# First loads in order of need on one queue, VectorE takes the first 19 low halves, first norm on columns

## What was changed

SyncE issues every load of the start in one order: the first part of the columns, three units, the two constants needed first, three units, x in two halves between further units, and the rest of columns and constants after unit 19 or 20. VectorE makes the low halves of units 0 to 18, GpSimd those from 19 on. The modulation groups use banks 3, 4, 5 and 3. The squares are summed token by token into one column each (a slice of the squares as the stationary side, one column moving), root and reciprocal are taken on 128x4, and four transposes spread the result into bank 7, from where VectorE reads it. Lambda, recurrence constants and sink values are made after the norm, and TensorE's steps are interleaved.

```diff
+EARLY = 19
+ADA_BANK = [3, 4, 5, 3]
@@ sync
-                sp.dma_start(cols[:, :], ins["cols"]).then_inc(columns_loaded, 16)
-                for u in range(RING):
-                    sp.dma_start(whole(ring, u), stream[u]).then_inc(loaded[u], 16)
+                load_columns(0, COLS["final_g"], first_columns_loaded)
+                for u in range(3):
+                    load(u)
+                load_consts(CONSTS["swap"], CONSTS["swa"], ident_loaded)
+                for u in range(3, 6):
+                    load(u)
+                load_x(0)
+                load(6)
+                load(7)
+                load_x(1)
+                for u in range(8, EARLY + 1):
+                    load(u)
+                load_columns(COLS["final_g"], N_COLS, columns_loaded)
+                load_consts(0, CONSTS["swap"], consts_loaded)
+                load(EARLY + 1)
+                load_consts(CONSTS["swa"], N_CONSTS, consts_loaded)
+                for u in range(EARLY + 2, 4 * RING):
+                    load(u)
@@ tensor
+                def squares_by_token(st, part):
+                    for k in part:
+                        pe.wait_ge(*when(st, "sq", k))
+                        for i in range(4):
+                            mm = pe.matmul(banks[6][:, i:i + 1], sq2(k)[:, P * i:P * (i + 1)], mean_of[:, 0:1],
+                                           start=(k == 0 and i == 0), stop=(k == KD - 1), skip_group_check=True)
...
+                def spread_both(st):
+                    claim(7)
+                    pe.wait_ge(*when(st, "scale"))
+                    for i in range(4):
+                        mm = pe.transpose(banks[7][:, P * i:P * (i + 1)], var[:, 8 + i:9 + i].broadcast_to([P, P]),
+                                          const("ident", P))
...
-                for g in range(4):
-                    ada_products(0, g, UNITS["ada0a"] + 4 * g)
-                    if g == 0:
-                        pe.wait_ge(consts_loaded, 16)
-                    ada_turn(0, g)
-                    if g == 1:
-                        stats_both("n0")
+                first_ada(0)
+                first_ada(1, [0])
+                pe.wait_ge(ident_loaded, 16)
+                ada_turn(0, 0, ADA_BANK[0])
+                first_ada(1, [1])
+                squares_by_token("n0", range(4))
+                first_ada(1, [2, 3])
+                squares_by_token("n0", range(4, KD))
+                first_ada(2, [0])
+                ada_turn(0, 1, ADA_BANK[1])
+                first_ada(2, [1, 2, 3])
+                spread_both("n0")
+                first_ada(3, [0])
+                ada_turn(0, 2, ADA_BANK[2])
+                first_ada(3, [1, 2, 3])
+                ada_turn(0, 3, ADA_BANK[3])
@@ vector
+                def early_low(u0, u1):
+                    for u in range(u0, u1):
+                        dve.wait_ge(unit_high, u + 1)
+                        dve.tensor_tensor(whole(ring_low, u), whole(ring, u), whole(ring_high, u).bitcast(fp32),
+                                          ALU.subtract).then_inc(unit_ready, 1)
...
+                early_low(0, 7)
+                modulations(0, 0)
+                early_low(7, 10)
+                dve.wait_ge(*when("n0", "stats"))
+                dve.tensor_scalar(var[:, 0:4], banks[6][:, 0:4], 0.0, EPS_RMS, ALU.max, ALU.add
+                                  ).then_inc(*mark(dve_done, "n0", "var"))
+                modulations(0, 1)
+                early_low(10, 12)
+                dve.wait_ge(*when("n0", "root"))
+                dve.reciprocal(var[:, 8:12], var[:, 4:8]).then_inc(*mark(dve_done, "n0", "scale"))
+                early_low(12, 14)
+                modulations(0, 2)
+                gains_of(0, 0, 0, 4)
+                early_low(14, 17)
+                dve.wait_ge(*when("n0", "scale_row"))
+                def rest_of_gains():
+                    early_low(17, 18)
+                    modulations(0, 3)
+                    gains_of(0, 0, 4, KD)
+                    early_low(18, EARLY)
+                scaled_both("n0", 0, 0, 0, rows=banks[7], midway=rest_of_gains)
...
-                modulations(0, 0)
-                modulations(0, 1)
-                norm_both("n0")
-                invert(0)
-                invert(1)
-                modulations(0, 2)
-                modulations(0, 3)
-                gains_of(0, 0)
-                scaled_both("n0", 0, 0, 0)
@@ gpsimd
-                with pool.Fori(0, N_UNITS // RING) as r:
+                pool.wait_ge(unit_ready, EARLY)
+                for u in range(EARLY, 4 * RING):
+                    low_part(0, u)
+                with pool.Fori(4, N_UNITS // RING) as r:
```

More of the change, by code:

```diff
@@ L205, in write_program @@
         loaded = [sem(f"unit_loaded_{s}") for s in range(RING)]
+        first_columns_loaded = sem("first_columns_loaded")
+        ident_loaded = sem("ident_loaded")
         unit_high = sem("unit_high")
@@ L210, in write_program @@
         consts_loaded = sem("consts_loaded")
-        x_loaded = sem("x_loaded")
+        x_loaded = [sem("first_x_loaded"), sem("second_x_loaded")]
         bias_loaded = sem("bias_loaded")
@@ L510, in _, with load, load_columns, load_consts @@
             def _(sp):
-                sp.dma_start(cols[:, :], ins["cols"]).then_inc(columns_loaded, 16)
                 stream = ins["units"]
-                for u in range(RING):
-                    sp.dma_start(whole(ring, u), stream[u]).then_inc(loaded[u], 16)
+                def load(u):
+                    if u >= RING:
+                        sp.wait_ge(unit_used, u + 1 - RING)
+                    sp.dma_start(whole(ring, u), stream[u]).then_inc(loaded[u % RING], 16)
+                def load_columns(c0, c1, semaphore):
+                    sp.dma_start(cols[:, c0:c1], ins["cols"][:, c0:c1]).then_inc(semaphore, 16)
+                def load_consts(c0, c1, semaphore):
+                    sp.dma_start(consts[:, c0:c1], ins["consts"][:, c0:c1]).then_inc(semaphore, 16)
+                def load_x(half):
+                    a = KD * T * half
+                    sp.dma_start(xt[:, a:a + KD * T], ins["x"][:, a:a + KD * T]).then_inc(x_loaded[half], 16)
+                load_columns(0, COLS["final_g"], first_columns_loaded)
[16 more added lines that the diff above has]
+                    load(u)
                 rounds = N_UNITS // RING
-                with sp.Fori(1, rounds) as r:
+                with sp.Fori(4, rounds) as r:
                     for s in range(RING):
@@ L522, in _ @@
                 for u in range(rounds * RING, N_UNITS):
-                    sp.wait_ge(unit_used, u + 1 - RING)
-                    sp.dma_start(whole(ring, u), stream[u]).then_inc(loaded[u % RING], 16)
+                    load(u)
                 for k in range(KD):
@@ L636, in tokens, with ada_products @@
                     return lambda k, t: (hi(k, s, n)[:, P * t:P * (t + 1)], lo(k, s, n)[:, P * t:P * (t + 1)])
-                def ada_products(l, g, u, part=range(4)):
+                def ada_products(l, g, u, part=range(4), b=7):
                     if 0 in part:
-                        claim(7)
+                        claim(b)
                     for e in part:
@@ L647, in ada_products @@
                             c4 = cond4[:, 4 * k:4 * k + P]
-                            one = pe.matmul(banks[7][:, :], c4, w[0], start=(k == 0), stop=False)
-                            mm = pe.matmul(banks[7][:, :], c4, w[1], start=False, stop=(k == KD - 1))
+                            one = pe.matmul(banks[b][:, :], c4, w[0], start=(k == 0), stop=False)
+                            mm = pe.matmul(banks[b][:, :], c4, w[1], start=False, stop=(k == KD - 1))
                             release(one)
@@ L653, in ada_products, with ada_turn @@
                         mm.then_inc(*mark(proj_ready, "ada", l, g))
-                        reader[7] = ("ada_rows", l, g)
-                def ada_turn(l, g):
+                        reader[b] = ("ada_rows", l, g)
+                def ada_turn(l, g, b=7):
                     pe.wait_ge(*when("ada_rows", l, g))
                     for t in range(4):
-                        mm = pe.transpose(banks[7][:, 4 * t:4 * t + 4], ada_rows[0:4, P * t:P * (t + 1)],
+                        mm = pe.transpose(banks[b][:, 4 * t:4 * t + 4], ada_rows[0:4, P * t:P * (t + 1)],
                                           const("ident", P)[0:4, 0:4])
                     mm.then_inc(*mark(proj_ready, "ada_cols", l, g))
-                    reader[7] = ("ada_colsread", l, g)
+                    reader[b] = ("ada_colsread", l, g)
+                def squares_by_token(st, part):
[4 more added lines that the diff above has]
+                                           start=(k == 0 and i == 0), stop=(k == KD - 1), skip_group_check=True)
+                        if k == KD - 1:
+                            mm.then_inc(*mark(stats_ready, st, "stats"))
+                            reader[6] = (st, "statsread")
```

(111 more changed lines are left out.)

## The computation

```python
mod_x = jnp.split((jax.nn.silu(c) @ ada_w[layer] + ada_b[layer])[:, None, :], 6, axis=-1)
mod_c = jnp.split(jax.nn.silu(c_ctx) @ ada_w[layer] + ada_b[layer], 6, axis=-1)
h_x = modulate(rmsnorm(x, norm_g[layer, 0]), mod_x[0], mod_x[1])      # h * (1 + scale) + shift
h_c = modulate(rmsnorm(ctx, norm_g[layer, 0]), mod_c[0], mod_c[1])
... = h_x @ w_in, h_c @ w_in
```

## The kernel as it stood

| | us |
|---|---|
| median of three runs | 2852.74 (2847.81 to 2857.97) |
| profiled execution | 2847.64, span 2845.9 |
| TensorE busy, whole span | 2644.8 (93%) |
| VectorE / ScalarE / GpSimd busy | 39% / 51% / 66% |
| TensorE busy, 0 to 28.6 | 8.40 |
| TensorE busy, 28.6 to 50.2 | 17.02, granted clock 0.68 |
| TensorE busy, 50.2 to 70.1 | 11.97, granted clock 0.78 |
| TensorE busy, 81.5 to 200 | 118.50 of 118.50, granted clock 1.00 |

### One profiled run, no edit

How to read it: one execution, slowest core, us unless ns; L and a number is a source line. 1 busy time by engine, 2 the same in 40 slices (tenths; PEclk the granted TensorE clock), 3 DMA queues, 4 the chain that set the end, 5 groups by cost and what they waited for, 6 DMA issues and landing times.

```text
span 2845.9 us, 52856 instructions
## 1 busy us (share of the span) xinstructions
PE 2644.8 (93%) x19796; PEld 2495.4 (88%) x19796; DVE 1105.9 (39%) x2638; ACT 1452.5 (51%) x2562; POOL 1870.3 (66%) x789
## 2 busy tenths in 40 slices
PE   5998898999989999999989997999999899989998
PEld 3796778999978789998889997899978899978998
DVE  2316644111134731134343356343433433453434
ACT  4326644444444654444555566565555555455655
POOL 6436646888856778864558865578655588635786
PEclk8999999999999999998999998999999999999999
DMA  6224434555534455542335543345433355413454
GB/s 238 89 82 163 141 114 145 180 176 188 181 122 137 159 181 180 183 159 94 119 120 183 184 143 118 118 163 184 149 119 118 120 184 180 139 70 116 164 183 141
DMA packets 115060, 421.73 MB, mean 148 GB/s; under 512 B 12768, under 2 KB 13792, under 8 KB 114400
## 3 DMA queue, kind: packets, MB, share of 16 engines
q1 hardware_dynamic: 114336, 413.39, 43.3%
q10 hardware_dynamic: 576, 6.23, 0.5%
HBM read 418.52 MB, written 1.05 MB: 147 GB/s over the span
## 4 chain that ended last, share of the span: by engine, by line
PE 56%; issue 19%; POOL 17%; DVE 5%; ACT 2%; DMA 0%; POOLq 0%; SPq 0%; DVEq 0%; ACTq 0%
POOL ring_low L2137 17%; PE bank L561 10%; PE bank L562 10%; PE bank L567 10%; PE bank L552 7%; PE bank L553 6%; PE bank L554 6%; PE bank L835 2%; PE bank L806 2%; PE bank L688 1%; ACT scr L1240 1%; PE bank L853 1%; DVE scr L1611 1%; PE bank L820 0%; DMA ring<-in_units 0%
## 5 line engine op out<-in xcount | busy, mean ns | idle before, releaser
L2137 POOL TENSOR_TENSOR ring_low<-ring,ring_high 128x1024 fp32r<-128x1024 f32 x785 | 1870.1, 2408 | 957.7 <-ACT ring_high L1115 747.4
L561 PE MATMUL bank<-high,ring_high 128*128 128x256 f32 (+1 forms) x3372 | 857.6, 290 | 11.2 <-ACT vt L1151 8.5
L562 PE MATMUL bank<-low,ring_high 128*128 128x256 f32 (+1 forms) x3372 | 850.6, 288 | 0.0
L561 PEld LDWEIGHTS bank<-high,ring_high 128*128 128x128 f32 x3372 | 648.0, 192 | 18.7 <-issue 9.4
L562 PEld LDWEIGHTS bank<-low,ring_high 128*128 128x128 f32 x3372 | 648.1, 192 | 6.4
L1347 ACT ACTIVATE ring_high<-ring 128x1024 fp32r<-128x1024 f32 x448 | 467.5, 1052 | 94.6 <-DMA ring<-in_units 94.4
L567 PE MATMUL bank<-high,ring_low 128*128 128x256 f32 (+1 forms) x3372 | 491.8, 288 | 0.0
L567 PEld LDWEIGHTS bank<-high,ring_low 128*128 128x128 f32 x3372 | 445.5, 192 | 5.6
L1115 ACT ACTIVATE ring_high<-ring 128x1024 fp32r<-128x1024 f32 x337 | 351.2, 1054 | 134.2 <-DMA ring<-in_units 133.4
L552 PE MATMUL bank<-hid_high,ring_high 128*128 128x256 f32 x1232 | 349.5, 284 | 10.4 <-DVE hid_low L1891 8.4
L553 PE MATMUL bank<-hid_low,ring_high 128*128 128x256 f32 x1232 | 348.6, 283 | 0.0
(11 more groups left out here) (208 smaller groups left out, 3347.0 us busy)
## 6 DMA issues: line engine op xcount, KB each, us to landing
ring<-in_units SPq DMA_DIRECT2D x785, 512.0 KB, 3.3
xt<-in_x ACTq DMA_DIRECT2D x1, 2048.0 KB, 14.1
nbias<-in_bias ACTq DMA_DIRECT2D x1, 1536.0 KB, 7.2
consts<-in_consts ACTq DMA_DIRECT2D x1, 1472.0 KB, 8.3
vt<-in_mem ACTq DMA_DIRECT2D x1, 1024.0 KB, 6.6
out_x<-xt SPq DMA_DIRECT2D x8, 128.0 KB, 1.7
cols<-in_cols SPq DMA_DIRECT2D x1, 711.0 KB, 8.1
```

Of the source, the lines that this page charges most:

```text
L561: first = pe.matmul(out, w[0], x[0], start=start, stop=False)
L562: pe.matmul(out, w[0], x[1], start=False, stop=False)
L2137: pool.tensor_tensor(whole(ring_low, u), whole(ring, u), whole(ring_high, u).bitcast(fp32), ALU.subtract).then_inc(unit_ready, 1)
```

## Expected

TensorE was taken as the bound only from the projection on; 7 + 27 + 7 + 2 and about 4.5 us more start it near 46 instead of 75.5, 29.5 us less, giving 2823 us, range 2813 to 2836.

## Measured

The kernel needs nearly the same time, 0.34% less.

| | before | after |
|---|---|---|
| median of 12 runs, us | 2850.27 (2841.90 to 2857.97) | 2843.63 (2827.61 to 2852.34) |
| profiled execution, us | 2847.64, span 2845.9 | 2849.37, span 2847.6 |
| granted clock of the profiled execution | 0.963 | 0.959 |

The ratio is 0.9966, 95% interval 0.9952 to 0.9981: about 10 us or 0.34% faster (0.0034 x 2850.27 is 9.7 us), where 27 were forecast. The two profiled executions end within 2 us of each other, so their whole spans don't show the gain. The stretches have to be compared one by one. Of the changed kernel's twelve runs the fastest had a granted clock of 0.965, the slowest 0.956.

A forecast was written before the change was run, and what follows sets the result against it.

The forecast's parts named there:

- The first product near 7 us: Start of the prologue: with small columns and unit 0 in front, rounding starts near 4.5, first product near 7: about 11 us.
- low halves of 1.2 us: Prologue units: VectorE's subtraction takes about 1.2 us at 1024 columns, an estimate, against GpSimd's 2.49 us a unit.
- The projection near 46 us: End of the prologue: first projection starts near 46 instead of 75.5 us, 29.5 us less; near 39 or 55 by clock.
- The terms 7, 27, 7 and 2: Prologue in us: first product 7, sixteen units paced by TensorE 27, thin products and transposes 7, turns 2; last modulation product near 42.
- 4.5: Between last modulation product and projection: rows, turn, gains and one more low half on VectorE take about 4.5 us.
- 6 to 8 us with their transposes: Norm in the prologue: 32 thin products and four transposes, some 6 to 8 us, replace 9.2 us of wide sums.
- What is won comes off the end almost whole, and nothing behind it changes: From the projection at 75.50 us on: TensorE runs nearly without a gap, so time won earlier shortens the run almost wholly.
- The sentence on the other side: VectorE's in-order waits stall the stream and delay evacuation behind the norm; projection no earlier, about 2856 us; slower 0.02.
- the likeliest case: Whole kernel: 2823 us, with faster by over 0.3% given a chance of 0.92.

## Afterwards

### Why the prediction was wrong

The forecast was 2823 us, 27 to 30 us faster; the change is about 10 us faster (median 2843.63, ratio 0.9966). The main cause: TensorE stands still for 8.3 us before its first rotation of a query tile, waiting for VectorE, whose eight sums over the attention bias had lost their slack and ran beside GpSimd's low halves.

**The first product near 7 us and low halves of 1.2 us: right.** It starts at 7.54 instead of 18.72, with small columns and the first unit issued ahead of x and the constants. The 19 subtractions on VectorE took 1.222 us each; the forecast had extrapolated 1.2 from rows of 256 and 512 columns. With the low halves put back on GpSimd the projection starts 15.2 us later and the kernel takes 2858.87 us against 2843.83 on the same chip.

**The projection near 46 us: right in size.** It started at 52.53 us in the first trace and at 47.92 in a second one of the same kernel, against 75.50 before: 23.0 and 27.6 us won, 29.5 forecast. The terms 7, 27, 7 and 2 add up to 43 us for the last modulation product and not to 42; it started at 45.87 in the first trace, and the projection 6.7 us behind it, where 4.5 had been put. The norm's thin products were sized 6 to 8 us with their transposes. The thin sums alone took 10.8 us in the first trace, of which a part ran at half the clock, and 7.4 in the second. With the wide form put back the projection moved by 0.4 us only, so the form of the sums mattered little.

**"What is won comes off the end almost whole, and nothing behind it changes": this step failed.** It took TensorE as the bound from the projection on because it had been busy there in the kernel before. It was busy there because VectorE's other work had slack: in the kernel before, the bias was loaded and its sums were done by 89.5 us, 9 us before the first rotation at 98.83. The change takes VectorE's small tables (lambda, recurrence, sinks) out of the idle start, puts them behind the norm, moves the bias load behind those, and leaves the bias sums ahead of the rotations. So TensorE came to the first rotation at 76.7 us and stood still until 85.00, and then worked 6 us at half clock. That is 8.3 us and about 3 more, and of the 23.0 us won at the projection 11.0 are left when weight unit 40 is rounded. With the eight sums moved behind the first rotations, and nothing else, the wait and the half clock are gone: unit 40 comes 27.9 us earlier than in the kernel before instead of 16.0 (second trace), and the kernel takes 2827.42 us against 2843.83 for the changed kernel on the same chip, by the ratios to the kernel before 22.0 us faster instead of 9.4. This is the main cause of the small gain: about 12 us.

**The sentence on the other side had the mechanism.** It named VectorE in series with low halves and norm, delaying what stands behind the norm. It gave that only as the way to lose everything; the likeliest case held nothing of it. The change as described showed it: whatever is moved behind the norm stands in front of the first rotation.

**Why the sums took 9.6 us instead of 3.8.** VectorE's sums and GpSimd's low halves each read two operands from SBUF, and where they met they took turns instead of sharing. With only the bias load issued earlier, the eight sums lay beside five low halves: 14.74 us, close to the plain sum of both (5 x 2.4 and 8 x 0.48 is 15.8). With GpSimd held besides until they were done they took 3.84. Had they taken 3.8 us in the changed kernel, they would have ended near 78.3 and not at 84.1, and the wait would have been some 2.5 us instead of 8.3, an estimate from the first trace: so the late load and the order cost about 2.5 us and the conflict with GpSimd the rest. In the kernel before GpSimd was the one to lose: its low half begun at 86.13 lasted 5.62 us instead of 2.4 and ended 2.3 us after the last sum.

```profile
86.13 5.62 POOL L2137 TENSOR_TENSOR ring_low<-ring,ring_high 128x1024 fp32r<-128x1024 f32 x1 [13.69 <-ACT ring_high L1115]
```

The Trainium skill, "SBUF — State Buffer", section "Who interferes with whom", says that a VectorE instruction with two SBUF inputs contends with a GpSimd instruction that reads SBUF, that whoever comes first has the shared ports for its whole instruction and that the other blocks. The trace agrees: with the bias loaded early, held sums last 2.69 to 2.76 us, the low halves beside them 2.65 to 2.78. So the change's own idea, to leave GpSimd out at the start, also decides this: from unit 19 on GpSimd runs several low halves in a row just where VectorE has its sums.

**What stays open.** Later in the run the clock falls to half in some executions and not in others. One such stretch near 2110 to 2140 us cost the profiled execution after 11 us (granted clock 0.69 against 1.00 before), was there in its repetition (0.68) and was absent with the sums moved. It makes the two profiled executions end alike, but not the gain over many executions small: the mean granted clock was 0.960 in 29 executions of the kernel before and in 24 of the changed one. A second form of the cure, which loads the bias early and holds GpSimd back, showed the same early gain in its trace (unit 40 rounded 26.3 us earlier than before, the end 24.4) and only 11.6 us in its median (13.4 by the ratio). That median is no better than that of the changed kernel with wide sums on the same chip, which keeps the wait (2833.76 and 2834.48). Its ten executions had a mean granted clock of 0.9607, the fifteen of the kernel before there 0.9622, which is 4 us more lost to half clock in all, while the first 200 us of its trace (0.97 against 0.92) lost 10 us less: by an estimate from these figures it lost 14 us more later in the run, the size of what is missing. Whether a shifted start makes such stretches more or less frequent, or chance did, these runs don't tell. So the cure is shown at the end of the run by one of its two forms, and at unit 40 by both.

### What to carry to other kernels

An engine that was busy all through a stretch is the bound only while everything it waits for keeps its slack. When the part ahead of the first projection shrinks by 23 us, list what the other engines must finish before the next hand-over, with times: here the bias sums had 9 us of slack and lost it. Work that nobody needs until later (bias sums, small tables) belongs behind the first hand-over in an in-order program, not in front of it. And such a VectorE sum with two SBUF inputs has to be priced by what GpSimd does at the time: 0.55 us alone, 2.7 us when it is held by a low half. One profiled execution of each kernel is not enough to judge 10 us: a single stretch at half clock was worth 11.

### What the runs showed of the hardware that was not expected

- Who wins between VectorE and GpSimd differed. In the kernel before, seven sums in a row went through at 0.55 us while one low half waited (5.62 us in all). With the bias loaded early, sums and low halves alternated one for one, five times.
- An earlier load made the conflict worse: against a trace of the changed kernel whose projection starts at nearly the same time, the sums started 4.9 us earlier and ended only 0.5 us earlier (80.18 to 79.69); five of them were held by low halves.
- 64 thin matmuls with one moving column took 303 ns each in one execution and 250 in another, 10.8 and 7.4 us in all; sixteen wide ones with 512 columns took 7.2 to 9.2. One column was hardly cheaper or dearer in all: there are four times as many matmuls, and each has its own load of 128x128 weights (270 and 197 ns). The forecast had counted 32 products; each shows as two matmuls.
- TensorE counted as busy with thin products from 23.7 to 30.3 us at a granted clock of 0.50 in the first trace; with wide sums at that place it was 1.00.
